# Token tiles in groups of two, four and three instead of two, three and four

### What does this kernel compute?

```python
u, v, q, k, vv, qm, gates = in_proj(x, w_in, ...)      # x @ w_in: 1024 x 7680, gelu, layer norm, sigmoid
g_out = spatial_gate(u, v, w_s, b_s)                   # per chunk of 128 tokens
sb_out = sb_prompt(q, k, vv, sb_bias)                  # or sb_sample over 16 cached pages a sequence
m_out = mem_attend(qm, mk, mv)                         # 256 memory tokens
mix = (gates[0] * (g_out @ w_br_g) + gates[1] * (sb_out @ w_br_sb) + gates[2] * (m_out @ w_br_m)) @ w_out
x1 = layer_norm(ALPHA * x + mix)
# PEER: 8 heads, top 16 of 128 x 128 experts
s = einsum('thpc,hpnc->thpn', x1 @ wq, subkeys)
idx, g = top 16 of the sums of the two top 16, softmax over them
hid = einsum('thkd,td->thk', u_tab[idx], x1)
y = layer_norm(ALPHA * x1 + einsum('thk,thkd->td', g * gelu(hid), v_tab[idx]))
```

### What does the change do?

Groups two and three swap their numbers of tiles: starts 0, 2, 6, 9 in place of 0, 2, 5, 9. The limit of peer rows beside the second group stays at (1 x 32 + 24) x 4 = 224 (242 steps with the opening); that of all rows beside the front goes from (4 x 32 + 24) x 4 = 608 to (5 x 32 + 24) x 4 = 736, so that 512 in place of 384 lie beside the third group, and the tail starts three quarters into tile 5 in place of tile 4, with 352 row sets in place of 480. The shares are set anew; those of the second group add up to 270, of which 242 can be used. The third group has two prompt tiles beside the sampled one, in place of three. In the route of the group of four tiles there is one buffer for the scores in place of two. The numbers of output weight parts loaded ahead are swapped, and so is which group gets its first projection weights ahead. The branches for `tiles == 1` are not reached here.

```diff
--- before.py
+++ after.py
@@ -264,7 +264,7 @@
                 src = dr["w_in"][u] if u < FM + TM else dr["w_mem"][u - FM - TM]
                 sp.dma_start(wbuf[u % 2][:], src).then_inc(w_loaded[u % 2], 16)
             following.load(sp)
-            for n in range(2):
+            for n in range(min(2, tiles)):
                 done = per_fm * FM + n + 1
                 for slot in range(4):
                     sp.wait_ge(stored.sems[slot], 16 * len(range(slot, done, 4)))
@@ -559,9 +559,8 @@
 class PromptAhead:
 
 
-    HR = 3
-
     def __init__(self, nc, side, sem, dr, g, tile0, tiles):
+        self.HR = HEADS if tiles == 1 else 3
         self.dr, self.tile0, self.tiles = dr, tile0, tiles
         self.keys = (tile0 + tiles) * P
         self.ph = ph = Phase(nc, f"at{g}", side)
@@ -1007,7 +1006,8 @@
             load_x(0)
             for i in range(max(own.n_parts, 2), 4):
                 own.load_part(sp, i)
-            load_x(1)
+            if tiles > 1:
+                load_x(1)
             for dst, src in ((lng[:], "ln1_g"), (lnb[:], "ln1_b"), (ident[:], "ident")):
                 sp.dma_start(dst, dr[src]).then_inc(const_loaded, 16)
             for n in range(2, tiles):
@@ -1110,12 +1110,12 @@
     ph, keysT, wbuf, keys_loaded, w_loaded = own.ph, own.keysT, own.wbuf, own.keys_loaded, own.w_loaded
     with ph.ctx:
         queries = ph.sb("queries", [P, 2 * PH, T])
-        stage = [ph.sb(f"st{i}", [P, 2 * PH * NK]) for i in range(2)]
+        stage = [ph.sb(f"st{i}", [P, 2 * PH * NK]) for i in range(1 if tiles > 3 else 2)]
         bank = [ph.ps(f"b{i}", [P, 512]) for i in range(4)]
         score_ps = ph.ps("score", [P, 2 * PH * NK])
         query_ready, query_kept = sem("query_ready"), sem("query_kept")
         scored, score_kept = sem("scored"), sem("score_kept")
-        s_stored = Store([sem(f"s_stored{i}") for i in range(2)])
+        s_stored = Store([sem(f"s_stored{i}") for i in range(len(stage))])
         per_unit = 2 * NC
         jobs = [(u, b, c) for u in range(8) for b in range(2) for c in range(NC)]
         places = 1 + len(jobs) + tiles
@@ -1160,13 +1160,13 @@
                 act.activation(queries[:, 2 * u + b, c0:c0 + n], bank[j % 4][:, 0:n], ACT.Copy).then_inc(query_kept, 1)
                 bg.scalar(act, "route", j + 1, places)
             for n in range(tiles):
-                s_stored.wait_free(act, n % 2)
+                s_stored.wait_free(act, n % len(stage))
                 for half in range(2):
                     c = slice(half * PH * NK, (half + 1) * PH * NK)
                     act.wait_ge(scored, 2 * n + half + 1)
-                    act.activation(stage[n % 2][:, c], score_ps[:, c], ACT.Copy).then_inc(score_kept, 1)
+                    act.activation(stage[n % len(stage)][:, c], score_ps[:, c], ACT.Copy).then_inc(score_kept, 1)
                 act.wait_ge(score_kept, 2 * n + 2)
-                s_stored.start(act, n % 2, dr["scores"][tile0 + n], stage[n % 2][:])
+                s_stored.start(act, n % len(stage), dr["scores"][tile0 + n], stage[n % len(stage)][:])
                 bg.scalar(act, "route", 1 + len(jobs) + n, places)
             s_stored.wait_all(act)
 
@@ -2188,11 +2188,11 @@
 
 GROUPS = (
     dict(tiles=2, shares=None),
-    dict(tiles=3, shares=dict(project=60, local=27, prompt=40, sum=66, mix=19, route=31)),
-    dict(tiles=4, shares=dict(project=70, local=32, prompt=39, sample=84, sum=96, mix=26, route=49)),
+    dict(tiles=4, shares=dict(project=70, local=31, prompt=45, sum=69, mix=21, route=34)),
+    dict(tiles=3, shares=dict(project=84, local=38, prompt=36, sample=150, sum=112, mix=32, route=63)),
 )
 assert sum(g["tiles"] for g in GROUPS) == TT
-MIX_PARTS_AHEAD = (4, 3, 1)
+MIX_PARTS_AHEAD = (4, 1, 3)
 
 
 def build(nc, dr):
@@ -2281,7 +2281,7 @@
                         if g == len(GROUPS):
                             return None
                         return ProjectAhead(nc, side, sem_of(own, f"g{g}_project", lasting), dr, g, starts[g],
-                                            GROUPS[g]["tiles"], g < 2)
+                                            GROUPS[g]["tiles"], g == 0 or GROUPS[g - 1]["tiles"] < 3)
                     return make
 
                 coming = project_ahead(0)(next(sides))
```

### What did one profiled run look like?

How to read it: one execution, slowest core, us unless ns; L and a number is a source line. 1 busy time by engine, 2 the same in 40 slices (tenths; PEclk the granted TensorE clock), 3 DMA queues, 4 the chain that set the end, 5 groups by cost and what they waited for, 6 DMA issues and landing times. The chain is left out here.

```text
span 4665.6 us, 38503 instructions
## 1 busy us (share of the span) xinstructions
PE 3341.9 (72%) x10704; PEld 1763.7 (38%) x10704; DVE 3076.5 (66%) x5905; ACT 1059.8 (23%) x2156; POOL 1362.7 (29%) x1280
## 2 busy tenths in 40 slices
PE   8779985557968895565454548966947778777876
PEld 7467642344535343343111113423423333333322
DVE  0121268996776878997565657888686766756754
ACT  1220111352211011465232222221111111111121
POOL 0000023332323233311111113433344444444442
PEclk9889997678989996676666669978979889999899
DMA  5345489788999999766999998999889999999988
GB/s 208 120 145 188 152 340 390 269 293 334 380 384 362 349 379 384 268 229 248 412 365 402 413 354 328 389 364 362 334 341 421 421 421 421 421 421 421 421 359 331
DMA packets 312718, 1579.70 MB, mean 339 GB/s; under 512 B 36728, under 2 KB 96300, under 8 KB 156015
## 3 DMA queue, kind: packets, MB, share of 16 engines
q0 software_dynamic: 158288, 1151.42, 61.9%
q1 hardware_dynamic: 123710, 377.41, 21.3%
q10 hardware_dynamic: 30560, 49.03, 2.8%
HBM read 1526.49 MB, written 50.99 MB: 338 GB/s over the span
## 5 line engine op out<-in xcount | busy, mean ns | idle before, releaser
L1722 POOL DMA_INDIRECT peer_row<-in_peer_uv,peer_staged x608 | 727.4, 1196 | 1910.7 <-DVE peer_y L1929 1822.6
L1913 DVE SCALAR_TENSOR_TENSOR peer_row<-peer_row,peer_x 128x1024 f32<-128x1024 f32 x608 | 741.4, 1219 | 216.9 <-DMA peer_row<-in_peer_uv,peer_staged 168.5
L1929 DVE SCALAR_TENSOR_TENSOR peer_y<-peer_row,peer_coef,peer_y 128x1024 f32<-128x1024 f32 x608 | 777.0, 1278 | 0.0
L2093 PE MATMUL tail_y<-peer_row,tail_diag 128*128 128x512 f32 x960 | 479.5, 658 | 199.3 <-ACT tail_diag L2106 199.3
L2093 PE MATMUL tail_y<-tail_row,tail_diag 128*128 128x512 f32 x960 | 466.1, 644 | 132.2 <-ACT tail_diag L2106 132.2
L903 PE MATMUL gs_gp<-gs_xT,gs_w 128*128 128x256 f32 (+2 forms) x1152 | 398.7, 501 | 47.2 <-ACT gs_gate L928 19.5
L279 PE MATMUL pr_b<-pr_xT,pr_w 128*128 128x256 f32 (+2 forms) x1152 | 384.5, 497 | 64.6 <-DMA pr_w<-in_w_in 40.3
L2093 PEld LDWEIGHTS tail_y<-peer_row,tail_diag 128*128 128x128 f32 x960 | 197.1, 211 | 481.0 <-issue 276.4
L2054 POOL DMA_INDIRECT peer_row<-in_peer_uv,tail_staged x240 | 270.9, 1129 | 331.9 <-PE tail_y L2093 265.3
L2054 POOL DMA_INDIRECT tail_row<-in_peer_uv,tail_staged x240 | 273.8, 1141 | 297.0 <-PE tail_y L2093 251.5
L2093 PEld LDWEIGHTS tail_y<-tail_row,tail_diag 128*128 128x128 f32 x960 | 193.9, 206 | 403.6 <-issue 231.1
(11 more groups left out here) (217 smaller groups left out, 4304.5 us busy)
## 6 DMA issues: line engine op xcount, KB each, us to landing
sa_kc<-in_cache_k SPq DMA_DIRECT2D x128, 512.0 KB, 13.4
sa_vc<-in_cache_v SPq DMA_DIRECT2D x128, 512.0 KB, 8.6
pr_w<-in_w_in SPq DMA_DIRECT2D x27, 2048.0 KB, 10.7
gs_w<-in_w_gate SPq DMA_DIRECT2D x36, 1024.0 KB, 9.2
rt_w<-in_w_q SPq DMA_DIRECT2D x24, 1024.0 KB, 8.9
gs_w<-in_w_br SPq DMA_DIRECT2D x24, 512.0 KB, 6.4
gs_w<-in_w_br SPq DMA_DIRECT2D x12, 1024.0 KB, 7.1
mx_w<-in_w_out SPq DMA_DIRECT2D x12, 1024.0 KB, 11.1
```

The source lines that it names most:

```text
L1722: pool.indirect_dma_start(out=self.row[b][:], out_offset=None, in_=dr["peer_uv"], in_offset=bass.IndirectOffsetOnAxis(ap=self.staged[slot] ...
L1913: v.scalar_tensor_tensor(out=self.row[b][:, 0:D], in0=self.row[b][:, 0:D], scalar=1.0, in1=self.x1[:], op0=ALU.mult, op1=ALU.mult, accum_o ...
L1929: v.scalar_tensor_tensor(out=self.y[:], in0=self.row[b][:, D:2 * D], scalar=self.coef[:, col:col + 1], in1=self.y[:], op0=ALU.mult, op1=AL ...
L2093: done = pe.matmul(part[:], diag[r % (2 * ROWS)][:], row[place(j, k)][:, D + hf * 512:D + (hf + 1) * 512], start=j == start and k == 0, st ...
```

### How long did it take before?

| | |
|---|---|
| median of three runs | 4668.91 us (4667.67 to 4675.19) |
| profiled execution | 4667.34 us, span 4665.6 us |
| granted TensorE clock, mean | 0.84 |
| busy: PE, DVE, ACT, POOL | 72%, 66%, 23%, 29% |
| DMA | 1579.70 MB, mean 339 GB/s |
| group 1 (2 tiles), no peer work beside it | 0 to about 515 us |
| group 2 (3 tiles) | about 515 to 1515 us |
| group 3 (4 tiles, with sampling) | about 1515 to 3382 us |
| tail | about 3382 us to the end |

### Did it help?

The edit cost 3.0% of the run time.

The changed kernel takes 4810.88 us (4802.78 to 4816.41) against 4668.29 for the kernel before: ratio 1.0303, 95% interval 1.0281 to 1.0325, slower by about 142 us. The profiled execution took 4802.78 us, its span is 4800.7.

A forecast was written before the change was run, and what follows sets the result against it. Two bounds were named; the DMA engines were taken as nearly full beside groups two and three and saturated in the tail, TensorE as setting the second group's gated sum. 4669 - 328 + 185 + 205 = 4731, 4735 us with the single buffer, range 4640 to 4815.

The forecast's parts named there:

- the rest of the third group: Third group outside sampling: 62 other moved rows would cost 159 us, less compute and idle DMA time take some: +20 us.
- A tile out of the tail gives 328 us: Tail: one whole tile of 128 gathered rows leaves it, -328 us.
- The second group grows by 205: Second group with a fourth tile: gated sum 254 to about 300, projection +55, route +35, attention +50, mix and local +20.
- the ratio 295 / 217 = 1.36: Second group's gated sum: TensorE 295 us with four tiles against 217 with three; same ratio claimed for projection and route.
- Sampling grows by 165: Third group's sampling stage, DMA full at 0.99: 84 to 150 rows, 66 x 2.56 = +165 us.
- The idle time I meant to fill: Third group: DMA idle time of 0.10 x 1867 = 187 us was to take some of the moved rows.
- The single buffer costs a few us: Single score buffer: each copy waits for a store, a few us in all, 4731 to 4735 us.
- The same price for a row set everywhere: A gathered row costs about 2.56 us of DMA wherever fetched; moving it within saturated stages gains nothing.

### Why was the prediction right in direction and too small?

Forecast 4735 us (4640 to 4815, slower with 0.75); measured 4811: +66 us forecast, +142 measured. The direction held, and so did the terms for the tail, the second group as a whole and the sampling stage. The term for the rest of the third group did not.

**Main cause.** The fourth tile of front work moved out of a group where a tile was worth 113 us into one where it costs 205. With the sizes 2, 4, 3 alone, the same 384 gathered row sets beside the third group as before and the single score buffer in it, the kernel took 4766.6 us, ratio 1.0226 of the 1.0303 in all: the second group grew from 971 to 1176 us, the third shrank only from 1873 to 1760. The second group has 224 row sets at hand, whatever its size, because only the first two tiles have been routed by then. So its extra time finds nothing to fetch: with four tiles its DMA engines stand idle 0.25 x 1177 = 294 us in place of 0.13 x 971 = 126. In its route they are at 0.30, with TensorE busy for 129 of 134 us. Projection, gated sum and route, where TensorE is busy nearly all the time, make 126 of the 206 us. The prompt attention makes 44, and there VectorE is the busier engine (218 of 239 us): with half of the background's weighted sum left out the stage fell to 219 us. Leaving out half of the products of projection, gates and queries shortened the second group by 112 us and the third by none (2132 against 2129).

**Second cause.** The 128 row sets moved out of the tail cost more beside the third group than in the tail: +369 against -330 us between the kernel with 384 and the one with 512 of them, both with groups of two, four and three tiles, +39 net.

**Step by step.**

- "A tile out of the tail gives 328 us": measured 329 (1290 to 961), the price of a tail tile being the same 327 us.
- "The second group grows by 205": measured 206. Gated sum 253 to 299 (forecast: about 300), route +35 (forecast +35), projection +45 (forecast +55), attention +44 (forecast +50), local branches and mix +36 (forecast +20). That the total meets the forecast so closely is in part luck: the misses of the parts cancel. And +55 does not follow from the ratio 295 / 217 = 1.36 that it was said to come from, which would give +77 on a stage of 214 us. TensorE's busy time in the projection grew by 57 us (192 to 249), and the stage grew by less, since it had 22 us without TensorE work before and 10 after.
- "Sampling grows by 165": measured 170 (607 to 777), with the DMA engines at 0.98 and 0.99. The product 66 x 2.56 is 169, not 165.
- **The step that failed: "the rest of the third group grows by only 20"**, because it has one tile less of projection, gated sum, routing and attention, and idle DMA time takes part of the 62 other row sets. It grew by 86, and these 66 us are nearly the whole of what the forecast lacked. The idle time I meant to fill (187 us before) largely goes away with the removed tile itself: with a tile less and no row set more it is 0.07 x 1760 = 123 us, and with 128 more row sets it is still 0.06 x 2129 = 128. As far as shares of two digits tell, the added row sets filled none of it. So I had counted in part the same relief twice. Taking the tile away gave 113 us (its largest part in the prompt attention, 251 to 179 us, with 27 row sets beside it in place of 39), 64 of which can be the idle time that went with it, and after that the 128 row sets cost 2.88 us each. Of the idle time that stays, 0.28 x 195 = 55 us lie in the prompt attention, where VectorE is busy for 173 of 195 us. Whether other shares for the stages of the third group would use it was not run.
- "The single buffer costs a few us": put alone into the kernel before it gave ratio 1.0020, about 9 us.
- The same price for a row set everywhere, 328 / 128 = 2.56 us: true in the tail, 0.3 us too low for the row sets added beside the third group. In sampling it holds over the whole step, 84 to 150 row sets for 170 us or 2.58 each. The third group moves less in a microsecond than the tail: 395 GB/s at a share of 0.99 in sampling, where a tail tile moves 421. The Trainium skill, page "DMA: Bandwidth & Descriptors", section "Where 436 GB/s comes from", puts the ceiling of the fabric at 435 GB/s and calls its 425 GB/s measurement near it; the tail's 421 GB/s lies just below both, while the mixed traffic of the third group stays further below. The same section of the Trainium skill lets the HBM side, at about 358 GB/s, bind transfers between HBM and SBUF; the tail's gathers out of HBM ran at 421 GB/s on this one core, and the measurement decides here.

The two reliefs, 113 us in the third group and 330 in the tail, do not pay for +205 and +369: +97 us for the sizes (4 + 205 - 113 + 1) and +39 for the row sets, with the trace of the changed kernel at +135.

### What carries over to other kernels?

When background work is laid beside a pipeline of stages, as the gathered row sets are here beside the front, ask of each group how much of it is ready by then, not only how much is moved. The second group grew by 206 us without more work beside it, and its idle DMA time grew by 168. The third group, whose DMA engines were at 0.90, gave back only 113 us for a tile of compute. Idle time that belongs to the work you remove can't be used again for the work you add. To split a change that moves two things, restore one of them alone and compare the stages.

### What did the runs show that was not expected?

A saturated share of the DMA engines is not one speed. At 0.99 in sampling they moved 395 GB/s, at 1.01 in a tail tile 421, and at 0.93 to 0.94 in the third group as a whole 366. Nor is the price of a row set one number. Going from 84 to 112 row sets beside sampling, with a prompt tile moved out of the group in the same step, took that stage from 607 to 669 us, 62 / 28 = 2.2 us each; going from 112 to 150 took it from 669 to 777 us, 108 / 38 = 2.8 us each. The tail fetches one in 2.56.

VectorE's work counts for about a fifth in a group that is mostly full of transfers: with half of the background's weighted sum left out, 263 us less of it shortened the third group by 54 us, 5 of them in sampling.
